# The first two gate groups of the next pass, woven into the end of the pass before

## The edit

The first two column groups (j = 0 and 1) of the first span of passes 1, 2 and 3 are split. Their weight take and their ga, gb and pa groups are laid out at the end of the fill of the pass before, behind its last flush, at 2.5 times their cost in the weave's count, as the units of a span's end are. Only their pb groups stay at the start of the new pass, behind `load_b`. Group j = 1 keeps its gates in a spare pair of buffers in `sb_act`, j = 0 in `eab`; the waits follow.

```diff
@@ gates(k, j)
+        if k % NSPAN == 0 and j < 2:
+            return out + ga + gb + [(0.0, pooled)] + pa, pb
         if j == 0:
             return out + ga + gb + [(0.0, pooled)] + pa + [("after", lambda: ("ld_b", 1, k) in self.emitted or self.load_b(k))] + pb
@@ body(k)
-                out += self.gates(k, j)
+                out += self.gates(k, j)[1] if k % NSPAN == 0 and j < 2 else self.gates(k, j)
@@ tokens(n)
-        return out + [(0.0, self.flush)]
+        out.append((0.0, self.flush))
+        if k + 1 < len(SPANS):
+            out += [(c * 2.5, f, c) for j in range(2) for c, f in self.gates(k + 1, j)[0]]
+        return out
@@ build_program
+        spare = [reg32[:, 8 * BLK + i * SPAN:8 * BLK + (i + 1) * SPAN] for i in range(2)]
...
-            return staged[staged_at(k, j, b)] if k < AHEAD else eab[b][:, :]
+            if k < AHEAD:
+                return staged[staged_at(k, j, b)]
+            return spare[b] if k % NSPAN == 0 and j == 1 else eab[b][:, :]
@@ ACT, ga and gb
+                    elif k % NSPAN == 0 and j == 1:
+                        act.wait_ge(*full(("dn", k - 1, KC - 1, 1)))
                     elif j:
-                        act.wait_ge(merged_done, nth[("pb", k, j - 1, b)])
+                        act.wait_ge(merged_done, nth[("pb", k, j - 2 if k % NSPAN == 0 and j == 2 else j - 1, b)])
@@ DVE, pb
-                        gates = eab[b][:, :]
+                        gates = gates_at(k, j, b)
```

## The computation

```python
def hybrid_layer(h, ...):
    hn = rmsnorm(h, g_mix)
    u, c_q, c_kv, k_rope, gate_a, gate_b = jnp.split(hn @ w_in, IN_OFFSETS, axis=-1)
    a = pool_mixer(u, pool_w, pool_scale)                 # (B, L, 512)
    ...                                                   # latents to q, k, v of 16 heads
    b = mla_attention(q_nope, q_rope, k_nope, k_rope, v)  # causal, (B, L, 1024)
    merged = jax.nn.sigmoid(gate_a) * (a @ w_pa) + jax.nn.sigmoid(gate_b) * (b @ w_pb)
    h = h + merged @ w_o
    hn = rmsnorm(h, g_ffn)
    return h + (jax.nn.silu(hn @ w_gate) * (hn @ w_up)) @ w_down
```

## The kernel as it stood

| | us |
|---|---|
| median of 3 runs | 4492.67 |
| the profiled execution's own time | 4491.02 |
| its span, slowest core | 4489.5 |
| PE busy | 4305.9 (96%) |
| ACT busy | 2302.3 (51%) |
| DVE busy | 1942.6 (43%) |
| chain of waits: PE | 86% |
| chain of waits: DMA, DVE, ACT, issue | 5%, 3%, 3%, 2% |

### Profiler output for the unedited kernel

One profiled execution on the slowest core, in us unless ns is written; L12 is line 12 of the kernel. 1 busy time (PEld: TensorE's weight loads), 2 busy tenths in 40 slices (PEclk: granted clock), 3 DMA queues, 4 the chain that ended last, 5 costly groups with the idle time before them and its releaser, 6 DMA issues.

```text
span 4489.5 us, 107997 instructions; the slowest of 8 cores (4474.3 to 4489.5 us)
## 1 busy us (share of the span) xinstructions
PE 4305.9 (96%) x37720; PEld 2856.2 (64%) x37720; DVE 1942.6 (43%) x4133; ACT 2302.3 (51%) x5027; POOL 605.4 (13%) x1583
## 2 busy tenths in 40 slices
PE   6899999999999999999999999999999999999998
PEld 3556666666666666666666656666666666666665
DVE  6755544254353334344254344434434434444443
ACT  5766765465464655455465465445455553222221
POOL 0122211111111111111111111111111111010000
PEclk8999999999999999999999999999999999999999
DMA  5344465575655555565564554565555457686775
GB/s 149 105 127 110 119 163 91 106 173 94 136 135 97 127 104 108 107 143 103 101 149 92 98 146 89 97 139 106 91 122 111 86 107 154 121 164 127 136 148 106
DMA packets 150897, 537.18 MB, mean 120 GB/s; under 512 B 28016, under 2 KB 68976, under 8 KB 120432
## 3 DMA queue, kind: packets, MB, share of 16 engines
q0 software_dynamic: 64560, 349.50, 45.0%
q1 hardware_dynamic: 85824, 180.78, 12.2%
HBM read 784.70 MB, written 82.41 MB: 193 GB/s over the span
## 4 chain that ended last, share of the span: by engine, by line
PE 86%; DMA 5%; DVE 3%; ACT 3%; issue 2%; SPq 0%; POOL 0%; DVEq 0%; ACTq 0%; POOLq 0%
PE ps L1103 69%; PE ps L1155 9%; PE ps L1182 5%; DMA sb_wb<-wst 3%; ACT sb_pt L1299 1%; PE ps L1175 1%; DMA hS<-sb_h 1%; ACT L1299 1%; PE ps L1134 1%; PE ps L1148 1%; DVE sb_act L1421 1%; DMA bS<-sb_bst 1%; DMA sb_act<-xB 1%; PE ps L1194 1%; DMA sb_hn<-gS 0%
## 5 line engine op out<-in xcount | busy, mean ns | idle before, releaser
L1103 PE MATMUL ps<-sb_hn,sb_wb 128*128 128x344 bf16 x11712 | 1886.5, 309 | 24.3 <-DMA sb_wb<-wst 9.3
L1299 ACT ACTIVATE sb_pt<-ps 128x512 bf16<-128x512 f32 (+4 forms) x2624 | 1296.2, 533 | 817.2 <-PE ps L1155 778.6
L1103 PEld LDWEIGHTS ps<-sb_hn,sb_wb 128*128 128x128 bf16 x11712 | 1133.4, 98 | 607.6 <-issue 41.3
L1103 PE MATMUL ps<-sb_act,sb_wb 128*128 128x344 bf16 x6720 | 1072.4, 310 | 34.3 <-DVE sb_act L1421 17.4
L1103 PEld LDWEIGHTS ps<-sb_act,sb_wb 128*128 128x128 bf16 x6720 | 653.4, 98 | 374.3 <-issue 47.6
L1155 PE MATMUL ps<-sb_qh,sb_kh 128*128 128x512 bf16 (+3 forms) x2560 | 851.3, 349 | 39.2 <-ACT sb_pt L1299 30.6
L1182 PEld LDWEIGHTS ps<-sb_vh,sb_pt 128*128 128x128 bf16 x8704 | 544.3, 98 | 219.7 <-issue 10.7
L1182 PE MATMUL ps<-sb_vh,sb_pt 128*128 128x65 bf16 x8704 | 666.4, 193 | 3.1 <-DVE sb_bp L1418 1.7
L1683 POOL TENSOR_SCALAR_AFFINE_SELECT sb_pt<-sb_pt 128x128 bf16<-128x128 bf16 (+1 forms) x1088 | 338.5, 321 | 2128.7 <-ACT sb_pt L1299 2120.2
L1299 ACT ACTIVATE sb_sg<-ps 128x344 f32<-128x344 f32 x576 | 263.5, 458 | 561.1 <-PE ps L1103 549.3
L1421 DVE SCALAR_TENSOR_TENSOR sb_sg<-sb_sg,ps 128x344 f32<-128x344 f32 x528 | 269.8, 511 | 633.5 <-ACT sb_sg L1299 633.2
(11 more groups left out here) (100 smaller groups left out, 2570.8 us busy)
## 6 DMA issues: line engine op xcount, KB each, us to landing
sb_wb<-wst POOLq DMA_DIRECT2D x182, 1024.0 KB, 9.4
sb_wb<-wst POOLq DMA_DIRECT2D x96, 704.0 KB, 7.5
sb_wb<-wst POOLq DMA_DIRECT2D x72, 768.0 KB, 8.3
sb_h<-xB SPq DMA_DIRECT2D x21, 1376.0 KB, 7.8
sb_bx<-bS SPq DMA_DIRECT2D x24, 688.0 KB, 10.0
hS<-sb_h SPq DMA_DIRECT2D x12, 1376.0 KB, 12.2
sb_h<-hS SPq DMA_DIRECT2D x12, 1376.0 KB, 7.4
bS<-sb_bst SPq DMA_DIRECT2D x128, 128.0 KB, 2.6
```

What stands on the lines that cost most here:

```text
L1103: ins = pe.do.matmul(o, a, c, start=i == 0, stop=i == len(pairs) - 1)
L1299: return act.do.activation(out=o, in_=i, func=f, **kw)
```

## Measured

About level: a run takes 0.2% less time than it did.

Over 22 runs of each on the same chips the kernel takes 4487.9 us (median) after the change, against 4497.57 us before: ratio 0.998, 95% interval 0.9972 to 0.9988. It is faster by about 9 us, clear of noise and far within 2%.

What follows compares the result with a forecast made beforehand. PE was taken to bound the kernel except at each pass's end. Third pass +4 us, the other two +1 each, clock +1 at most: +6 to +7, predicted as 4498 us, between 4485 and 4508.

Steps and rivals of the forecast that it cites:

- that the moved work touches only the pass ends: Whole pass: 80 matmuls per pass, 11.7 us, move across the stretch at its end; no change in the bodies was counted.
- 2 us per pass: Just ahead of the lone attention tail: scattered idle time of PE swallows moved work, estimated at 2 us per pass.
- The fill still ends with about 3% of the attention left: Pass end: weaving by shares with a lead of 1.03 moves the lone tail later and does not fill it.
- The rival forecast: Pass ends: woven gates fill the ScalarE-bound tail, PE gains some 6 us per pass, giving 4481 us; no separate chance given.
- The lost cover of the load of the attention output (`sb_bx`): Behind the last attention stores: PE stands until the load lands; third pass +6 us, others about 3 us each, before subtracting 2.
- The clock's part: After the longer stall at the pass end: the granted clock may drop for some microseconds, +1 us at most.

## Review

### Why the prediction was wrong

The prediction gave 4498 us with a range of 4485 to 4508 and a small loss of 6 to 7 us; the kernel took 4487.9 us against 4497.57, ratio 0.998 (0.9972 to 0.9988). The direction was wrong. That the time lay in the range is no merit: the range is 23 us wide for an effect of 9. (The terms also add up to 6 to 7 us where 4498 is 5.3 over the 4492.67 us that it started from.)

The main cause of the measured gain is that the moved work counts in the scheduler. The weave mixes attention tiles among the token-wise units by share of cost; units that count 29 us more at the end of a pass leave less attention in its body, and TensorE waits less there for ScalarE and VectorE. It lost 70.2 us in the three passes' bodies before and 53.6 after, and 9.8 us more at the pass ends, where the change is.

- **The step that failed: that the moved work touches only the pass ends.** The prediction summed idle time "just ahead of the tail" (2 us per pass) and waits behind it, and took the rest of each pass as it was, so the change in the bodies was put at nothing. But a weave by shares goes over the whole list: the 29 us at its end push about 20 attention tiles per pass out of everything before. In the stretches from the last merge product of a pass's first span to the pass's last down projection, where none of the moved groups stood, TensorE's lost time (idle, and half of the time busy at 1.2 GHz) fell by 16.6 us over three passes. A control with the same weight on units that do nothing, and no group moved, had the same bodies (51.9 us lost) and took 10.1 us less in the traces of the three passes; its timed ratio, 0.9983 (0.9958 to 1.0008), does not exclude 1 by itself. With the groups moved but without weight the bodies lost as much as before and the kernel took 1.0027 of it (1.0006 to 1.0048); 8 to 10 us of that is one long wait of this order.
- **"The fill still ends with about 3% of the attention left": right.** After the change the last 20 or so tiles still run alone at 0.49 us each, the pace of ScalarE's exponentials there (0.46 us each) and not of TensorE. The gate groups did not fill that tail. The rival forecast, that they would and the kernel take 4481 us, named a mechanism that did not happen, though its time was nearer; that is luck.
- **The lost cover of the load of the attention output (`sb_bx`): right, and sized well at the third pass's end.** TensorE was predicted to stand from the last transpose until the load has landed. It did, for 9.07 us on the slowest core; the mean waits of the three pass ends were 0.9, 1.6 and 8.1 us, where about 3 had been predicted for each of the first two. Before the change they were 0, 0.3 and 2.3 us. The clock's part, 1 us at most, held too: 2.3 us of busy time lost to 1.2 GHz behind the third pass's last transpose, against 1.6 before. On the changed kernel, with the load issued some 12 us earlier (10 us ahead of the third pass's last transpose and not 1.6 us behind it), the three passes took 12.2 us less in the traces and the kernel 0.9932 of the one before (0.9892 to 0.9971).
- **"2 us per pass" of idle time ahead of the tail that moved work would swallow: not seen.** From the last down projection to the last transpose TensorE was idle for 5.5, 6.4 and 6.1 us before and for 6.4, 6.1 and 7.1 after. At the third pass's end one wait of 3.6 us for VectorE (the normalised attention) went and one of 3.5 us for VectorE's copy of q came. In all, the pass ends lost 9.8 us more, where the prediction had 6 to 7.
- **Stays open.** The gain of the whole does not follow the weight: with half of it on empty units the traces show 4.8 us more than before, with one and a half 2.3 us less, with the full weight 10.1 us less, and cores of one trace differ by 6 to 19 us. The time lost in the bodies does fall with the tiles that left them (about 70, 63 and 53 us for 0, 25 to 31 and 60 tiles over three passes) and no further with 87. On top of it single waits of up to 11 us, at the same place on most cores, appear and vanish with the order. Three were traced: one of 2.86 us behind two table loads in the kernel before; one of 7.5 us, with the groups moved at plain cost, behind a store that stood in the queue after a store of h that took 12.68 us to land; one of 7.6 us, with half the weight on empty units, behind pooling scans in VectorE's order. None can be told from the weight. The full weight is one lucky point of four among those tried.

### What to carry to other kernels

Where a scheduler spreads one list over another by shares, adding or weighting a unit anywhere moves every unit: compare the whole stretches between common landmarks on all cores, not only the place that was edited, and run the weight without the work as a control. Before moving work forward, look at what it was covering: here 7.6 us of products in front of a load were its cover, and issuing the load 12 us earlier on top of the change was worth more (12 us) than the change itself (9 us); what it would bring the kernel before was not measured. A gain of 0.2% from a new order may be the absence of one or two long stalls; the neighbours of the setting show whether it is a trend. For each long stall, look at what stands in front of the late step on its own engine and in its queue: the order there is the plan's.

### What the hardware showed that was not expected

- The granted clock was 0.50 and 0.55 in the stretches in and behind a stall of 9.07 us, and the 32 matmuls that followed it took 7.35 us, against 4.83 on a core that had no stall in front of them and kept the full clock: 2.5 us beside the stall itself.
- A table load is 1.28 us in ScalarE's order, and two of them with three short activations kept the exponentials away long enough for TensorE to wait 2.86 us, in a kernel where ScalarE is busy for 51%.
- A store of h took 12.68 us to land. The load behind it in the queue waited for it, a store behind that load was issued only then, and TensorE, which needs neither, stood for 7.5 us.
